# One-hot columns move from GpSimd to ScalarE, and the dense steps' first product becomes plain f32

## The diff under test

POOL keeps the gathers only. The one-hot columns are made on ACT, by four `Abs(column - iota)` and one `Relu(1 - that)` over all four. The first dense product takes U and x whole, in plain f32, in place of three fp32r products, so U and x are no longer split. V is split as before, and its upper parts now have four buffers to themselves. The diff, cut to its core (`WHOLE` holds all steps for "u", none for "v"):

```diff
+        x_whole = flat_n[:, :, D0:D0 + DN]
+        WHOLE = {"u": frozenset(range(NKEYS)), "v": frozenset()}
+        SPLIT = [c for c, (kind, n) in enumerate(DENSE_ORDER) if n not in WHOLE[kind]]
+        SPLIT_AT = {c: i for i, c in enumerate(SPLIT)}
...
 # TensorE, first_layer(n)
-                pe.wait_ge(w_ready, BY_DVE - (CONV1 - CONV0) - (VLOW1 - VLOW0) + n + 1)
-                for k in range(DT):
-                    last = three(ps[:, H_BANK[n], 0:DN], [d_high[c % 4][:, k, :], d_low[c % 8][:, k, :]],
-                                 [x[:, k, D0:D0 + DN] for x in (hi2, parts(3))], k == 0, k == DT - 1)
+                if n in WHOLE["u"]:
+                    pe.wait_ge(*dense_landed(c))
+                    for k in range(DT):
+                        last = mm(ps[:, H_BANK[n], 0:DN], d_raw[c % 8][:, k, :], x_whole[:, k, :], start=k == 0, stop=k == DT - 1)
...
 # ScalarE
+            def hot_columns(q):
+
+                a, b, rows_, cols, gate_of = hot(q)
+                act.wait_ge(s["tok_out"], 5 + 4 * q // P)
+                if q == 0:
+                    act.wait_ge(chunk_done, CHUNKS)
+                if q >= 3:
+                    act.wait_ge(s["gate_mm"], q - 2)
+                for i in range(4):
+                    apart = fn(b[:, i, :], iota, ACT.Abs, scale=-1.0, bias=cols[:, i:i + 1])
+                link(apart)
+                fn(b, b, ACT.Relu, scale=-1.0, bias=iota[:, 1:2]).then_inc(s["hot_col"], 1)
...
 # ScalarE, dense_upper(kind, n)
                 c = CHUNK_OF[kind, n]
+                if n in WHOLE[kind]:
+                    return
...
 # ScalarE, in the loop over pairs, after take_gates and take_choice
+                for q in HOT_AT.get(pair, ()):
+                    hot_columns(q)
...
 # VectorE: the lower part of x is no longer made
-                    v.tensor_tensor(parts(3)[:, :, D0:D0 + DN], x_dense, hi2[:, :, D0:D0 + DN].bitcast(F32), ALU.subtract
-                                    ).then_inc(s["x_set"], 1)
...
 # GpSimd
-                for i in range(4):
-                    last = g_.tensor_scalar(b[:, i, :], iota, cols[:, i:i + 1], None, ALU.is_equal)
-                last.then_inc(s["hot_col"], 1)
...
-                g_.tensor_tensor(d_low[c % 8], d_raw[c % 8], d_high[c % 4].bitcast(F32), ALU.subtract).then_inc(w_ready, 1)
...
-            for e in range(PAIRS + 2):
+            for e in range(PAIRS + 4):
...
-            for n in range(STEPS_D):
-                if n + 2 < STEPS_D:
-                    dense_low(n + 2)
-                if n + 4 < STEPS_D:
-                    gather(PAIRS + n + 4)
+            for n in range(STEPS_D - 4):
+                gather(PAIRS + n + 4)
```

More of the change, by code:

```diff
@@ L447, in build @@
         a_parts = [h_r[:, 2 * DT + 4 * i:2 * DT + 4 * i + 4, :] for i in range(3)]
+        a_whole = [flat_h[:, 2 * DT * P + 4 * P * i:2 * DT * P + 4 * P * i + DN] for i in range(3)]
         a_full = [flat_h[:, 3584 + DN * i:3584 + DN * i + DN] for i in range(2)]
@@ L454, in build @@
         CHUNK_OF = {of: c for c, of in enumerate(DENSE_ORDER)}
+        WHOLE = {"u": frozenset(range(NKEYS)), "v": frozenset()}
+        SPLIT = [c for c, (kind, n) in enumerate(DENSE_ORDER) if n not in WHOLE[kind]]
+        SPLIT_AT = {c: i for i, c in enumerate(SPLIT)}
+        HALVED = [n for n in range(STEPS_D) if n not in WHOLE["v"]]
+        HALVED_TO = [sum(m <= n for m in HALVED) for n in range(STEPS_D)]
         H_BANK = [6, 7] + [(6, 0, 1)[(_s - 2) % 3] for _s in range(2, STEPS_D)]
@@ L1357, in first_layer @@
                     pe.wait_ge(s["d_gelu"], n - 2)
-                pe.wait_ge(w_ready, BY_DVE - (CONV1 - CONV0) - (VLOW1 - VLOW0) + n + 1)
-                for k in range(DT):
-                    last = three(ps[:, H_BANK[n], 0:DN], [d_high[c % 4][:, k, :], d_low[c % 8][:, k, :]],
-                                 [x[:, k, D0:D0 + DN] for x in (hi2, parts(3))], k == 0, k == DT - 1)
+                if n in WHOLE["u"]:
+                    pe.wait_ge(*dense_landed(c))
+                    for k in range(DT):
+                        last = mm(ps[:, H_BANK[n], 0:DN], d_raw[c % 8][:, k, :], x_whole[:, k, :], start=k == 0, stop=k == DT - 1)
+                else:
+                    high = d_high[SPLIT_AT[c] % 4]
+                    pe.wait_ge(v_low_dve, VLOW1 - VLOW0 + SPLIT_AT[c] + 1)
+                    for k in range(DT):
+                        last = three(ps[:, H_BANK[n], 0:DN], [high[:, k, :], d_low[c % 8][:, k, :]],
+                                     [x[:, k, D0:D0 + DN] for x in (hi2, parts(3))], k == 0, k == DT - 1)
                 last.then_inc(chunk_done, 1)
@@ L1366, in second_layer @@
                 c = CHUNK_OF["v", n]
-                pe.wait_ge(s["a_low"], n + 1)
-                pe.wait_ge(v_low_dve, VLOW1 - VLOW0 + n + 1)
-                v2 = [x.rearrange("p k m -> p (k m)") for x in (d_high[c % 4], d_low[c % 8])]
+                if n in WHOLE["v"]:
+                    pe.wait_ge(s["a_set"], n + 1)
+                    pe.wait_ge(*dense_landed(c))
+                    v1 = d_raw[c % 8].rearrange("p k m -> p (k m)")
+                else:
+                    pe.wait_ge(s["a_low"], HALVED_TO[n])
+                    pe.wait_ge(v_low_dve, VLOW1 - VLOW0 + SPLIT_AT[c] + 1)
+                    v2 = [x.rearrange("p k m -> p (k m)") for x in (d_high[SPLIT_AT[c] % 4], d_low[c % 8])]
                 for u, t in enumerate(DENSE):
                     for half in range(2):
+                        if n in WHOLE["v"]:
+                            last = mm(ps[:, Y_BANK[t] + half, :], a_whole[n % 3][:, u * P:u * P + P],
+                                      v1[:, half * 512:half * 512 + 512], start=False, stop=n == STEPS_D - 1)
+                            continue
                         last = three(ps[:, Y_BANK[t] + half, :], [a_parts[n % 3][:, 2 * i + u, :] for i in range(2)],
@@ L2107, in dense_upper @@
                 c = CHUNK_OF[kind, n]
+                if n in WHOLE[kind]:
+                    return
+                at = SPLIT_AT[c]
                 act.wait_ge(*dense_landed(c))
-                if c == 0:
+                if at == 0:
                     act.wait_ge(s["gate_mm"], DN // 4)
-                if c == 2:
+                if at == 2:
                     act.wait_ge(s["resid"], 1)
-                if c >= 4:
-                    act.wait_ge(chunk_done, CHUNKS + c - 3)
-                fn(d_high[c % 4], d_raw[c % 8], ACT.Copy).then_inc(hi_ready, 1)
+                if at >= 4:
+                    act.wait_ge(chunk_done, CHUNKS + SPLIT[at - 4] + 1)
+                fn(d_high[at % 4], d_raw[c % 8], ACT.Copy).then_inc(hi_ready, 1)
+            iota = const("iota")
             for n in range(2):
@@ L2160, in _ @@
                     act.wait_ge(chunk_done, CHUNKS)
-                    fn(hi2[:, :, D0:D0 + DN], x_dense, ACT.Copy).then_inc(s["x_act"], 1)
+                    fn(x_whole, x_dense, ACT.Copy).then_inc(s["x_act"], 1)
                 if pair in GATE_AT:
@@ L2178, in _ @@
                     dense_upper("u", n + 2)
[L2179 to L2182, removed]
+                if n not in WHOLE["v"]:
+                    act.wait_ge(s["a_set"], n + 1)
+                    if n >= 3:
+                        act.wait_ge(chunk_done, CHUNKS + CHUNK_OF["v", n - 3] + 1)
+                    fn(a_parts[n % 3][:, 0:2, :], a_full[n % 2].rearrange("p (a b) -> p a b", b=P), ACT.Copy).then_inc(s["a_hi"], 1)
                 e, g = PAIRS + n, buffer(PAIRS + n)[0]
@@ L2864, in _, with dense_low @@
                 if pair == X_LO_AT:
-                    v.memset(zero_row, 0.0).then_inc(s["x_set"], 1)
                     dve.wait_ge(s["x_act"], 2)
-                    v.tensor_tensor(parts(3)[:, :, D0:D0 + DN], x_dense, hi2[:, :, D0:D0 + DN].bitcast(F32), ALU.subtract
-                                    ).then_inc(s["x_set"], 1)
+                    v.memset(zero_row, 0.0).then_inc(s["x_set"], 2)
                 for q in HOT_AT.get(pair, ()):
                     hot_rows(q)
+            def dense_low(kind, n):
+                if n not in WHOLE[kind]:
+                    c = CHUNK_OF[kind, n]
+                    dve.wait_ge(hi_ready, CHUNKS + SPLIT_AT[c] + 1)
+                    v.tensor_tensor(d_low[c % 8], d_raw[c % 8], d_high[SPLIT_AT[c] % 4].bitcast(F32), ALU.subtract).then_inc(v_low_dve, 1)
+            dense_low("u", 0)
+            dense_low("u", 1)
             scale_out(0)
@@ L2877, in _ @@
                         dve.wait_ge(gate_back, 16 * (b + 1))
-                    if n < 2:
+                    product = a_full[n % 2]
+                    if n < 3:
                         dve.wait_ge(s["resid"], 1)
-                    else:
-                        dve.wait_ge(s["a_hi"], n - 1)
+                    if n in WHOLE["v"]:
+                        product = a_whole[n % 3]
+                        if n >= 3:
+                            dve.wait_ge(chunk_done, CHUNKS + CHUNK_OF["v", n - 3] + 1)
```

(27 more changed lines are left out.)

## The computation

```python
# _peer(x, w_pq, sub_keys, expert_u, expert_v), shortened
best_s, pos = lax.top_k(cand_s, P_TOPK)          # 16 experts for each of 8 heads: 128 per token
gate = jax.nn.softmax(best_s, axis=-1)
def block(args):                                  # for 128 tokens at a time
    xt, it, gt = args
    u = expert_u[it]
    h = jax.nn.gelu(jnp.einsum('td,tkd->tk', xt, u), approximate=False)
    v = expert_v[it]
    return jnp.einsum('tk,tkd->td', gt * h, v)
y = lax.map(block, (xb, ib, gb))
```

## Baseline

| what | value |
|---|---|
| time, median of 3 runs | 3021.01 us (3018.0 to 3023.53) |
| the profiled execution | 3019.18 us, span 3017.3 us |
| busy share of the span | PE 90%, PEld 73%, DVE 69%, ACT 44%, POOL 44% |
| 1810 to 1985 us (one-hot work, 175 us): busy | PE 129.07, DVE 163.45, ACT 74.22, POOL 159.05 us |
| 1985 to 2130 us (denser one-hot work, 145 us): busy | PE 106.57, DVE 82.85, ACT 52.32, POOL 105.90 us |
| POOL one-hot compare, 128x128 (L2996) | 752 ns mean |
| ACT scaled copy, 128x128 (L2148) | two in 0.68 us |
| ACT taking the gates, 128x512 (L2102) | 1040 ns mean |

### Its profile

How to read it: one execution, slowest core, us unless ns; L and a number is a source line. 1 busy time by engine, 2 the same in 40 slices (tenths; PEclk the granted TensorE clock), 3 DMA queues, 4 the chain that set the end, 5 groups by cost and what they waited for, 6 DMA issues and landing times.

```text
span 3017.3 us, 39483 instructions
## 1 busy us (share of the span) xinstructions
PE 2722.7 (90%) x14380; PEld 2191.9 (73%) x14380; DVE 2070.9 (69%) x3362; ACT 1317.4 (44%) x2414; POOL 1330.6 (44%) x846
## 2 busy tenths in 40 slices
PE   7999999998989999998999987776988889889897
PEld 6776688885778888897886544444777777778786
DVE  2165444315776324594267999975699999999998
ACT  4255322224675533456343434433444444444444
POOL 3212344440000044431443339986646556556664
PEclk9999999999999999999999998887899999999999
DMA  4111233333320133212348998876789989899995
GB/s 149 52 36 62 70 97 97 98 105 121 136 70 22 48 93 97 77 50 87 95 135 333 342 361 306 298 271 247 270 309 342 339 297 352 316 324 344 338 350 211
DMA packets 155070, 584.43 MB, mean 194 GB/s; under 512 B 16960, under 2 KB 51200, under 8 KB 119184
## 3 DMA queue, kind: packets, MB, share of 16 engines
q1 hardware_dynamic: 103872, 282.62, 27.7%
q0 software_dynamic: 36864, 268.45, 23.8%
q10 hardware_dynamic: 14160, 31.04, 2.9%
HBM read 556.82 MB, written 25.25 MB: 193 GB/s over the span
## 4 chain that ended last, share of the span: by engine, by line
PE 50%; DVE 21%; issue 18%; ACT 8%; DMA 1%; POOL 0%; ACTq 0%; DVEq 0%; SPq 0%; PEldq 0%; PEld 0%; POOLq 0%
PE ps L657 12%; PE ps L658 12%; PE ps L659 12%; DVE arena L2814 4%; PE ps L1427 3%; DVE h_all L2883 3%; ACT h_r L2115 2%; ACT w_hi L2115 2%; PE ps L1343 2%; DVE w_hi_f L2824 1%; PE ps L811 1%; DVE slot_r L2895 1%; DVE ring_r L2895 1%; ACT hgel L2186 1%; DVE h_all L2814 1%
## 5 line engine op out<-in xcount | busy, mean ns | idle before, releaser
L2911 POOL TENSOR_TENSOR ring_r<-ring,w_hi 128x1024 fp32r<-128x1024 f32 x171 | 416.1, 2434 | 1037.9 <-ACT w_hi L1470 921.2
L657 PE MATMUL ps<-hi_r,w_hi 128*128 128x512 f32 (+1 forms) x1640 | 603.0, 368 | 28.1 <-DVE low_r L2341 7.1
L659 PE MATMUL ps<-hi_r,ring_r 128*128 128x512 f32 (+1 forms) x1608 | 574.2, 357 | 0.0
L658 PE MATMUL ps<-slot_r,w_hi 128*128 128x512 f32 (+1 forms) x1416 | 499.9, 353 | 0.0
L657 PEld LDWEIGHTS ps<-hi_r,w_hi 128*128 128x128 f32 x1640 | 314.1, 192 | 90.2 <-issue 26.8
L1470 ACT ACTIVATE w_hi<-ring 128x1024 fp32r<-128x1024 f32 x171 | 180.6, 1057 | 417.1 <-PE ps L659 411.3
L659 PEld LDWEIGHTS ps<-hi_r,ring_r 128*128 128x128 f32 x1608 | 306.5, 191 | 43.7
L2983 POOL DMA_INDIRECT arena<-in_experts,arena x190 | 257.5, 1355 | 128.1 <-PE ps L1427 92.4
L658 PEld LDWEIGHTS ps<-slot_r,w_hi 128*128 128x128 f32 x1416 | 271.5, 192 | 42.2 <-issue 6.5
L2814 DVE SCALAR_TENSOR_TENSOR arena<-arena 128x1024 f32<-128x1024 f32 x106 | 296.5, 2797 | 0.0
L658 PE MATMUL ps<-slot_r,h_r 128*128 128x256 f32 (+1 forms) x764 | 244.9, 321 | 0.0
(11 more groups left out here) (445 smaller groups left out, 6644.3 us busy)
## 6 DMA issues: line engine op xcount, KB each, us to landing
ring<-in_weights SPq DMA_DIRECT2D x211, 512.0 KB, 3.5
ring<-in_dense_u SPq DMA_DIRECT2D x65, 512.0 KB, 6.7
arena<-in_experts SPq DMA_DIRECT2D x65, 512.0 KB, 5.8
ring<-in_experts SPq DMA_DIRECT2D x63, 512.0 KB, 5.4
arena<-in_dense_u SPq DMA_DIRECT2D x63, 512.0 KB, 7.0
gate_rows<-arena SPq DMA_DIRECT2D x16, 1024.0 KB, 9.2
arena<-gate_rows SPq DMA_DIRECT2D x16, 1024.0 KB, 12.5
h_rest<-h_all ACTq DMA_DIRECT2D x2, 2048.0 KB, 8.1
```

Of the source, the lines that this page charges most:

```text
L657: mm(out, x[0], y[0], start=start, stop=False)
L658: mm(out, x[0], y[1], start=False, stop=False)
L659: return mm(out, x[1], y[0], start=False, stop=stop)
L2911: g_.tensor_tensor(low, raw, w_hi[:, n % PAIR].bitcast(F32), ALU.subtract).then_inc(w_ready, 1)
```

## Timing with the edit

Change in run time: -4.1%.

The changed kernel took 2898.54 us (median of four runs, 2889.68 to 2899.12) against 3019.78 us, a ratio of 0.959 with a 95% interval of 0.9569 to 0.9611: 121 us less. The profiled execution after is the quickest of its four, with a span of 2887.9 us, so the two traces differ by 129.4 us.

A forecast was written before the change was run, and what follows sets the result against it. DVE, held up by POOL, was taken to bound the dense steps, and PE after the change. Gains of 38 us there, about 20 in the late one-hot stretch and perhaps 5 earlier make 63 us: 2958 us, range 2920 to 2995.

The forecast's parts named there:

- DVE set the pace of the dense steps because POOL held it up: Dense steps: DVE busy 392.98 of 400 us, of which POOL's subtraction holds it up by about 1.5 us a step.
- PE would then set the pace: Dense steps after the change: DVE falls to some 5 us a step, PE's own step becomes 6.3 us.
- 6.4 us for a dense step: Dense step forecast at 6.4 us against 6.70 before: a gain of 0.3 us by 128 steps, 38 us.
- The second product: PE's product with V in each dense step, taken as 2.84 us beside about 3.44 us of plain f32 products.
- 0.1 us a step: Dense steps: transfers at 6.2 us a step at a full share, close behind PE's 6.3, so 6.4 was taken.
- The late one-hot stretch: Gather loop, 1985 to 2130 us: columns moved to ACT, a pair from about 12 to 10 us, about 20 us gained.
- POOL's contention: Gather loop before the late one-hot stretch: lifting POOL's contention gives perhaps 5 us.
- The way to the other side: Gather loop: columns on in-order ACT delay the diagonals that free gather buffers, adding 140 us, about 3,100 us; 0.06 slower.

## Looking back

### Why the prediction was wrong in size and right in direction

The prediction forecast 63 us less; measured were 121 us less.

The main cause of the outcome: POOL's elementwise work, the subtraction that made the lower part of U, left the 128 dense steps, where it had held DVE up. From the first gate product of these steps to the last it took 850.3 us before and takes 781.6 after, 68.6 us less; the four rows are those of the two products, before and then after:

```profile
2148.53 0.50 DVE L2883 TENSOR_TENSOR h_all<-gtmp,arena 128x256 f32<-128x256 f32 x1 [14.66 <-DMA arena<-gate_rows]
2998.78 0.42 DVE L2883 TENSOR_TENSOR h_all<-gtmp,arena 128x256 f32<-128x256 f32 x1
...
2087.46 0.42 DVE L2937 TENSOR_TENSOR h_all<-gtmp,arena 128x256 f32<-128x256 f32 x1 [14.19 <-DMA arena<-gate_rows]
2869.07 0.42 DVE L2937 TENSOR_TENSOR h_all<-gtmp,arena 128x256 f32<-128x256 f32 x1 [1.79 <-ACT gtmp L2217]
```

With one subtraction a step put back on POOL alone, its result unused, this stretch took 853.1 us and the kernel 2968.3, 70 us more than the changed kernel's 2898.5. ACT, freed from splitting U, and the four buffers of V were left there as in the changed kernel, so the gain is not theirs. The second cause is the one-hot columns, which left POOL's queue: with them back on POOL the kernel took 2955.2 us, 57 us more.

**DVE set the pace of the dense steps because POOL held it up: right.** The prediction read 1.5 us of delay a step from one gate product of DVE. That product took 0.70 us on average before and 0.43 us after, and the dot product behind it, which was hit in other steps, 2.59 and 1.22 us, as the rows by line show, for 2200 to 2800 us before:

```profile
L2814 DVE SCALAR_TENSOR_TENSOR arena<-arena 128x1024 f32<-128x1024 f32 x74 | 191.4, 2587 | 0.0
...
L2883 DVE TENSOR_TENSOR h_all<-gtmp,arena 128x256 f32<-128x256 f32 x89 | 61.9, 695 | 7.3 <-ACT gtmp L2176 6.6
```

and after:

```profile
L2856 DVE SCALAR_TENSOR_TENSOR arena<-arena 128x1024 f32<-128x1024 f32 x81 | 98.7, 1218 | 0.0
L2937 DVE TENSOR_TENSOR h_all<-gtmp,arena 128x256 f32<-128x256 f32 x96 | 40.8, 425 | 143.9 <-ACT gtmp L2217 143.6
```

The shapes are the same; only POOL's subtraction is gone. More often than the gate product (21 of 88 took over 1 us) it was the dot product that was held up: 55 of 89 took 3.4 us in place of 1.2, and none of either did after. Here, before, the dot product started 0.21 us behind the start of POOL's subtraction and ended 1.07 us behind its end:

```profile
2305.47 2.56 POOL L3003 TENSOR_TENSOR ring_r<-ring,w_hi 128x1024 fp32r<-128x1024 f32 x1 [2.21 <-ACT w_hi L2115]
2305.68 3.42 DVE L2814 SCALAR_TENSOR_TENSOR arena<-arena 128x1024 f32<-128x1024 f32 x1
```

The Trainium skill ("SBUF — State Buffer", Who interferes with whom) says that a DVE instruction with two inputs in SBUF contends with a GpSimd instruction that reads SBUF, and that the order of issue decides which of the two blocks. The trace agrees: the gate product, which had started behind POOL's subtraction, ended 0.28 us behind its end, both before and with the unused subtraction.

**PE would then set the pace: right.** It was busy for all of 600 us of dense steps after, while DVE had a quarter of its time free. The plain f32 product took the 3.44 us that the gather loop's products had foretold, 3.45 us in the chain of waits after:

```profile
2500.08 3.45 PE ps L1368 x16
```

**The step that failed: 6.4 us for a dense step, where it took 6.19.** Against 6.70 us before, that made a gain of 0.3 us by 128 steps, 38 us; the mean step fell from 6.69 to 6.15 us. Two terms were too large. The second product, that with V, had been read as 2.84 us from a step in which PE restarted after a wait; in the step of 6.19 us it takes 2.74 us, so PE's own step is 6.19 us and not 6.3. And 0.1 us a step was put on top because the transfers, at 6.2 us, seemed close behind; PE had no gap, so they cost nothing. The prediction had divided 334 GB/s by a DMA share of 0.93 and taken the quotient, 359 GB/s, as a ceiling. The steps after moved 360 GB/s at a share of 0.98, and with U split again, its lower part made by DVE, 381 GB/s at 1.00: the rate had followed the pace of the engines. Without the 0.1 us the forecast for the dense steps would have been 51 us, and with 2.74 us for the second product as well 65.

**The late one-hot stretch was mis-sized: 20 us forecast, 41 measured** from pair 51 to pair 63 of the gather loop, and some 7 more behind the last pair (836.2 us to the end with the columns back on POOL, 828.9 with them on ACT). The reason was right, columns that stand behind POOL's gathers: with POOL making the columns before the gathers, and nothing else changed, the kernel took 2925.7 us in place of 2955.2. The prices were off. From pair 53 to 63 a pair took 12.8 us before (128.1 by ten), not 12, and 9.0 us after (90.1 by ten), not 10, mostly because ACT makes a group of columns in 1.9 us, not 2.2. ACT's timeline after:

```profile
2027.49 1.23 ACT L2124 ACTIVATE w_hi_f<-con,n_all 128x128 f32<-128x128 f32 x4
2028.76 0.72 ACT L2126 ACTIVATE w_hi_f<-w_hi_f,con 128x512 f32<-128x512 f32 x1
2029.39 1.26 ACT L2124 ACTIVATE arena<-con,n_all 128x128 f32<-128x128 f32 x4
2030.68 0.72 ACT L2126 ACTIVATE arena<-arena,con 128x512 f32<-128x512 f32 x1
2031.31 1.26 ACT L2124 ACTIVATE arena<-con,n_all 128x128 f32<-128x128 f32 x4
```

Each group starts 1.9 us after the one before. ACT is the limit there now, busy 95.61 of 97 us.

**Smaller terms.** Pairs 25 to 51 gave 10.7 us where 5 were forecast for POOL's contention. With the columns back on POOL they took 196.4 us again (196.9 before, 186.2 after), so this is the columns' move; how much of it is contention was not tried. And 2.2 us came from DVE no longer making the lower part of x, which took 2.15 us and had been left out of the sum: with that part made again, pairs 0 to 25 took 163.5 us, as before.

**The way to the other side,** that ACT's columns would delay the diagonals by 140 us, did not come about: ACT had time to spare in the first part of the one-hot work (busy 130 of 171 us from 1784 to 1955 us, after), and in the late part its 9.0 us a pair were shorter than the 12.8 us of the loop through POOL.

**What the f32 product itself did:** it made the kernel slower than it could be. With U and x split again, three fp32r products, and U's lower part made by DVE, the kernel took 2862.3 us, 36 us less, at 5.8 us a step. Which engine sets the pace there was not tried: DVE was busy 575 of 600 us, PE 585, and the DMA share was 1.00. Eight plain f32 products of 256 columns take 3.4 us, the 24 fp32r products 2.87 us. The Trainium skill ("FP8 and Floating Point Precision", TensorE Precision Notes) gives a true f32 product four passes through the array. The trace has 0.43 us for an f32 product of 256 columns and 0.12 us for an fp32r one, a ratio of 3.6; the passes themselves are not seen in it.

What stays open: the granted clock was 0.78 of full speed from 1984 to 2118 us before, where PE waited for columns in each pair, and 0.96 in the late stretch after. Eight records of the one-hot product took 2.05 us in most places before (1.13 in some) and 1.13 us after, near the ratio of the two levels of 1.2 and 2.4 GHz. The clock rose with the pace in the runs between, too: 0.80 with the columns back on POOL, 0.85 with them ahead of the gathers. So how much of the 41 us is the clock, apart from the loop, is not shown.

### What to carry to other kernels

An engine that is 98% busy may be held up and not working: compare the mean time of one instruction in steps with and without a neighbour's work, and look whether its end follows the end of something on POOL. Moving elementwise work off POOL helped here even where it went to the busy DVE itself: 1.23 us of subtraction on DVE cost less than the 1.9 us that the 2.4 us on POOL had cost it. A transfer rate seen while an engine set the pace is no ceiling, and on an in-order queue what waits for a late consumer belongs behind what that consumer waits for.

### What was not expected of the hardware

- POOL's subtraction delayed DVE whether or not anybody read its result; in all, DVE was busy 6.5 us a step with it (585.43 us in 600 us, at 6.7 us a step) and 4.6 us without (447.45 us in 600 us, at 6.19).
- The transfers of the dense steps went from 327 to 381 GB/s over these kernels, with the same 584 MB in a whole execution, ending at a DMA share of 1.00. Rate divided by share rose with the rate: 359 GB/s (327 at 0.91), 367 (360 at 0.98), 381.
- ACT's `Abs` and `Relu` among GELUs brought no further table loads: the line of the gather loop's GELU has 14 `ACT_TABLE_LOAD` of 1283 ns, that of an exponential beside it (L2061 before, L2083 after) 16, and that of the dense steps' GELU 4, before and after alike.
